# Splitting the block-compression matmuls by K/V group instead of by k and v

**Trace summary.** How to read it: one execution, slowest core, us unless ns; L and a number is a source line. 1 busy time by engine, 2 the same in 40 slices (tenths; PEclk the granted TensorE clock), 3 DMA queues, 4 the chain that set the end, 5 groups by cost and what they waited for, 6 DMA issues and landing times. The chain is left out here.

```text
span 2129.8 us, 37884 instructions
## 1 busy us (share of the span) xinstructions
PE 2003.9 (94%) x15428; PEld 1748.4 (82%) x15428; DVE 861.0 (40%) x1666; ACT 573.2 (27%) x1168; POOL 155.4 (7%) x214
## 2 busy tenths in 40 slices
PE   5899889999989699897999999999999999999997
PEld 4767666565665698876888889999999999999997
DVE  6233025555612267731222224554335434442444
ACT  5133146555502124421111112221111211211121
POOL 4000101100030033320000000000000000000000
PEclk8999959999989799998999999999999999999999
DMA  8422443000073511212222113211111111112112
GB/s 238 64 67 92 186 124 96 2 2 2 2 214 133 183 33 33 52 42 58 65 74 75 47 56 98 60 49 35 47 58 42 39 55 52 39 40 59 40 35 96
DMA packets 164648, 148.13 MB, mean 70 GB/s; under 512 B 7681, under 2 KB 152018, under 8 KB 163586
## 3 DMA queue, kind: packets, MB, share of 16 engines
q1 hardware_dynamic: 153444, 123.77, 19.2%
q0 software_dynamic: 6208, 17.67, 3.3%
q10 hardware_dynamic: 4864, 4.84, 0.9%
HBM read 120.54 MB, written 29.99 MB: 71 GB/s over the span
## 5 line engine op out<-in xcount | busy, mean ns | idle before, releaser
L246 PE MATMUL psum<-xgh,t_wh 128*128 128x344 f32 x1056 | 338.0, 320 | 0.0
L247 PE MATMUL psum<-xgl,t_wh 128*128 128x344 f32 x1056 | 337.3, 319 | 0.0
L248 PE MATMUL psum<-xgh,t_wl 128*128 128x344 f32 x1056 | 337.2, 319 | 0.0
L248 PEld LDWEIGHTS psum<-xgh,t_wl 128*128 128x128 f32 x1056 | 198.5, 188 | 0.0
L247 PEld LDWEIGHTS psum<-xgl,t_wh 128*128 128x128 f32 x1056 | 198.3, 188 | 0.1
L246 PEld LDWEIGHTS psum<-xgh,t_wh 128*128 128x128 f32 x1056 | 198.3, 188 | 0.1
L246 PE MATMUL psum<-hh,t_wh 128*128 128x344 f32 x528 | 168.7, 319 | 0.0
L247 PE MATMUL psum<-hl,t_wh 128*128 128x344 f32 x528 | 168.3, 319 | 0.0
L248 PE MATMUL psum<-hh,t_wl 128*128 128x344 f32 x528 | 168.0, 318 | 0.0
L246 PE MATMUL psum<-xh,t_wh 128*128 128x344 f32 x384 | 136.4, 355 | 1.7 <-DVE t_wl L488 1.7
L488 DVE TENSOR_TENSOR t_wl<-t_raw,t_wh 128x1024 fp32r<-128x1024 f32 x100 | 121.9, 1220 | 34.3 <-ACT t_wh L436 29.2
(11 more groups left out here) (420 smaller groups left out, 3671.6 us busy)
## 6 DMA issues: line engine op xcount, KB each, us to landing
t_raw<-in_w_gate SPq DMA_DIRECT2D x22, 512.0 KB, 3.8
t_raw<-in_w_up SPq DMA_DIRECT2D x22, 512.0 KB, 3.8
t_raw<-in_w_down SPq DMA_DIRECT2D x24, 384.0 KB, 3.4
cmp_pages<-in_cache_kv SPq DMA_DIRECT2D x64, 128.0 KB, 2.2
t_raw<-in_w_in SPq DMA_DIRECT2D x16, 512.0 KB, 5.3
raw_n<-in_w_in SPq DMA_DIRECT2D x24, 256.0 KB, 3.6
r_raw<-in_w_in SPq DMA_DIRECT2D x12, 512.0 KB, 4.0
xh_copy<-xh SPq DMA_DIRECT2D x1, 4128.0 KB, 12.7
```

Source lines behind the costliest of these rows:

```text
L246: pe.matmul(out, wh, xh, start=(first and k == 0), stop=False)
L247: pe.matmul(out, wh, xl, start=False, stop=False)
L248: mm = pe.matmul(out, wl, xh, start=False, stop=(last and k == n - 1))
```

**Old kernel.**

- median of 3 executions: 2138.02 us (2131.43 to 2141.82)
- profiled execution: 2131.43 us, span 2129.8 us
- mean granted clock of TensorE: 0.963
- TensorE matmul busy: 2003.9 us (94%)
- TensorE weight load busy: 1748.4 us (82%)
- VectorE / ScalarE / GpSimd busy: 861.0 / 573.2 / 155.4 us

**Reference program.**

```python
def compress_block(rows, w1, w2):
    h = jax.nn.gelu(jnp.einsum('bnjgd,jde->bnge', rows.astype(jnp.float32), w1.astype(jnp.float32)))
    return jnp.einsum('bnge,ef->bngf', h, w2.astype(jnp.float32))
...
    cmp_rows = kv_all[:, :, :2].reshape(B, n_cmp, CMP_BLOCK, 2, G, HD)
    ck = rms_norm(compress_block(cmp_rows[:, :, :, 0], phi_k_w1, phi_k_w2), k_cmp_g)
    cv = compress_block(cmp_rows[:, :, :, 1], phi_v_w1, phi_v_w2)
```

**Patch.** The two column halves of TensorE are now given to the two groups instead of to k and v. Each step issues eight matmuls with 64 moving columns instead of four with 128: for each n one per group, with the same 32x64 weights loaded into either half. All 64 steps of k come first, then the 64 of v. The leading piece has 72 steps instead of 80, and seven instead of six steps lie between the transposes of one sample. The hidden values now lie as (group x feature) partitions for k and for v, so that the second projection takes the 128x128 weights `w2` whole (one matmul instead of two for k, eight instead of sixteen for v).

```diff
-            for g in range(GROUPS):
-                act.activation(h[:, g, :].rearrange("p (x n) -> p n x", n=4), c.psum[:, 0:4, g * NPG:(g + 1) * NPG],
+            for kv in range(2):
+                act.activation(h[:, kv, :].rearrange("p (g n) -> p n g", n=4), c.psum[:, 0:4, kv * NPG:(kv + 1) * NPG],
                                ACT.Gelu_apprx_tanh).then_inc(S["h"], 1)
...
             def compress(first, last):
-                for kv, d in order[first:last]:
-                    if kv and d == 0:
+                for x in range(first, last):
+                    kv, d = divmod(x, HD)
+                    if x == HD:
                         pe.wait_ge(S["w1v"], 64)
                     w = w1v if kv else w1k
                     for n in range(4):
                         r32 = slice(32 * n, 32 * n + 32)
-                        pages = cmp_pages[r32, :, kv * P:(kv + 1) * P].rearrange("t x (g d) -> t g x d", g=GROUPS)[:, :, :, d]
-                        mm = pe.matmul(c.psum[kv * HD:(kv + 1) * HD, n, 0:2 * NPG], w[r32, d, :], pages,
-                                       start=(d == 0), stop=(d == HD - 1), skip_group_check=True)
+                        for g in range(GROUPS):
+                            mm = pe.matmul(c.psum[g * HD:(g + 1) * HD, n, kv * NPG:(kv + 1) * NPG], w[r32, d, :],
+                                           cmp_pages[r32, :, kv * P + g * HD + d], start=(d == 0), stop=(d == HD - 1), skip_group_check=True)
                     if d == HD - 1:
                         mm.then_inc(S["p1"], 1)
 
-            order = [(0, d) for d in range(HD - 16)]
-            order += [(kv, d + (HD - 16 if kv == 0 else 0)) for d in range(16) for kv in range(2)]
-            order += [(1, d) for d in range(16, HD)]
-            compress(0, 80)
+            compress(0, 72)
             for s in range(NS):
-                x = 80 + 6 * s
+                x = 72 + 7 * s
                 turn(s, 0)
                 compress(x, x + 2)
                 turn(s, 1)
                 compress(x + 2, x + 4)
                 turn_window(s)
-                compress(x + 4, x + 6)
+                compress(x + 4, x + 7)
                 if s % 2:
                     score(s - 1)
             pe.wait_ge(S["h"], 2)
-            for g in range(GROUPS):
-                mm = pe.matmul(c.psum[g * HD:(g + 1) * HD, 0, 0:NB], c.w2[0:HD, 0, 0:HD], h[0:HD, g, :], start=True, stop=True)
-            mm.then_inc(S["p2"], 1)
+            pe.matmul(c.psum[:, 0, 0:NB], c.w2[:, 0, :], h[:, 0, :], start=True, stop=True).then_inc(S["p2"], 1)
             for s in range(NS):
-                for g in range(GROUPS):
-                    at = (s % 4) * P + g * HD
-                    mm = pe.matmul(c.psum[0:32, 1 + s // 4, at:at + HD], h[HD:P, g, s * 32:(s + 1) * 32], c.w2[HD:P, 1, HD:P],
-                                   start=True, stop=True)
+                mm = pe.matmul(c.psum[0:32, 1 + s // 4, (s % 4) * P:(s % 4 + 1) * P], h[:, 1, s * 32:(s + 1) * 32], c.w2[:, 1, :],
+                               start=True, stop=True)
             mm.then_inc(S["p2"], 1)
```

**After the run.** The edit cost 0.78% of the run time.

| | before | changed |
|---|---|---|
| median | 2141.82 us (2131.43 to 2143.05, 5 runs) | 2154.48 us (2143.73 to 2165.66, 5 runs) |
| profiled execution / span | 2131.43 / 2129.8 us | 2153.18 / 2151.5 us |
| mean granted clock of TensorE | 0.963 | 0.955 |
| matmul records in the trace | 15428 | 16434 |

The ratio is 1.0078 (95% interval 1.0052 to 1.0103): the change makes the kernel slower by 0.8%. The medians of the table are 12.7 us apart, which is 0.6%; over all 24 recorded executions of the changed kernel the median is 2156.34 us (2143.73 to 2165.66).

A forecast was written before the change was run, and what follows sets the result against it. TensorE's compression, bound by its tiles, was taken to set the end. Gains of 4 us in the leading piece, 4.5 us over the samples and under 0.5 us at the second projection summed to 8 to 9 us: likeliest 2130 us, range 2120 to 2142.

The forecast's parts named there:

- Bound by its tiles, not by its instruction count: Compression on TensorE, alone from 597 us, later between page transposes: tiles set its time, not the number of instructions.
- a gain of 4 us from the leading piece: First 72 steps: up to 13 us less by columns, only 4 us taken because instruction stops would come more often.
- If time goes with columns, a record costs 13.5 ns: Leading steps: half-width records at about 13.5 ns, a step 0.22 us, 72 steps about 16 us plus low clock.
- The 3 us forecast for the low clock: First 72 steps: some 3 us added at the low clock to about 16 us of work.
- The way to the other side: Leading steps: instruction supply under DMA load sets the pace, 12 us more than the stage gains, 2146 us; slower 0.12.
- a gain of 4.5 us: Samples: bank evacuation limits transpose pitch, from 1.59 to about 1.35 to 1.42 us; 0.6 us a sample over eight.
- Under 0.5 us: Second projection behind the compression, 0.65 and 1.97 us busy before: a gain of under 0.5 us.

**Why the prediction was wrong.**

The forecast was 2130 us (2120 to 2142), 8 to 9 us less than before; the kernel took 2154.48 us, 12.7 us more than the 2141.82 us of before (ratio 1.0078).

**The main cause.** The leading piece, the first 72 steps, became bound by the supply of instructions. Its 1152 matmul records arrive in blocks of 128 (256 instructions with their weight loads, one 16 KB packet). A block is worked off in 2.6 us, but the next burst starts 7.3, 6.2, 5.4, 4.0, 4.0, 3.5 and 3.5 us after the last. The pauses grew from 3.1 to 22.4 us, and the piece from 32.6 to 45.9 us. That the number of instructions is enough for a loss is shown by the kernel before with each matmul cut in two and nothing else changed: its pauses were 14.7 us, its piece 50.3 us and the whole 2163.58 us against 2143.57 beside it (ratio 1.0112). That it is the arrival of blocks is shown by its first four bursts after a pause: they start within 0.3 us of the changed kernel's though they last half as long again. The Trainium skill, "Runtime: NRT & Kernel Launch", section "Instruction fetch mechanics", states that an engine's instructions are refilled in 16 KiB blocks of 256 while it runs; the trace agrees, with bursts of 128 records and 17 packets, 0.28 MB in all. The same section calls the cost of crossing a block "mostly hidden"; here 22.4 us of it stood on the path, and the measurement decides.

**"Bound by its tiles, not by its instruction count": the step that failed.** The prediction said this of the compression and took a gain of 4 us from the leading piece; the piece lost 13.3 us. It had seen a stop in the kernel before (2.09 us on the weight loads, 1.64 us on the matmuls) and said that twice the instructions would stop more often, but worked out no price for one. The trace of before held it: where k and v take turns, 128 records are issued in about 3.5 us, yet the starts after the two stops there, at 622.92 and 628.29 us, are 5.4 us apart. The last burst of the piece starts at 628.29 us before, with 640 records in the piece, and at 643.33 us after, with 1152 records and so four more blocks: 15.0 us later. Less the later start of the piece (1.1 us) and its shorter end (0.6 us), that is the 13.3 us. With k and v taking turns over 64 steps instead of 32, at the old number of matmuls, the piece kept its 32.6 us and the pauses doubled to 6.2 us: the leading piece of before already ended about when its last block arrived.

**"If time goes with columns, a record costs 13.5 ns": too low, and the lesser error.** Within a burst it was 18 ns: 128 records start in about 2.3 us (2.62 less the last one's 0.33). The burst at 609.56 us, at a granted clock of 0.50 (1.2 GHz), took 2.62 us, and that at 636.42 us, at 1.00 (2.4 GHz), took 2.57 us. A pace that hardly follows the clock is not that of the columns alone. So even without pauses the 72 steps would need about 21 us (1152 x 18 ns), not 16. The 3 us forecast for the low clock were not there: inside such a burst it cost 0.05 us. The busy part did shrink, by 6.0 us (from 29.5 to 23.5); the pauses grew by 19.3.

**The way to the other side was the one that happened.** The prediction named instruction supply under DMA load, with a stop of 2 us a block and 2146 us, and gave slower by over 0.5% a chance of 0.12. The stops were 0.9 to 6.8 us. Only part of them needs the load. With the page loads held back to the end of the piece, the pauses fell from 22.4 to 15.3 us; and from 613 us on, with nothing in the DMA queues but six instruction packets, a burst still started only every 3.45 to 4.0 us.

**The samples: right in kind, too large.** The forecast was a gain of 4.5 us, from transposes 1.35 to 1.42 us apart, set by the evacuation of the one PSUM bank that they share. Measured were 1.44, 1.50 and 1.59 us, 4.53 us a sample without scores against 4.79, or 2.1 us over eight. The stage gained 3.0 us; the rest is that the first sample of before had run at the low clock in part (5.82 us from its first transpose to that of the next, with 1.11 us for four transpose records instead of 0.66), and that of the changed kernel had not. The first two intervals were set by the evacuation as forecast: it ended at 645.92 us and the next transposes started at 646.06. The third was overlooked: three steps lie there, not two, and their 48 records took 1.10 us, so TensorE set that interval.

**The second projection: no gain.** Under 0.5 us was forecast and 0.02 us lost was measured: one full-width matmul (0.70 us) for two (0.65), and eight of 128 columns (1.93 us) for sixteen of 64 (1.97).

**What stays open.** The slower stretch after the recurrent mixer stood in 15 of 22 executions before and in 20 of 24 after, if the gap in the times marks it; that is too few to tell whether the change makes it more frequent. Why the packets of instructions start up to 4.9 us after the burst before when loads run, and what fills the 1.2 to 1.6 us between the end of a packet and its burst, no run here shows.

**What to carry to other kernels.**

Cutting matmuls smaller to fill more of the array buys columns with instructions: count the records of the stretch, divide by 128, and compare each block's working time with the interval between bursts (3.45 to 4.0 us here on idle queues, 5.4 to 7.3 us beside the heaviest loads). If pauses ended by "issue" already stand 128 records apart, more use of the array alone is likely to come back as longer pauses, as it did when more steps were mixed. Fewer or wider instructions, or moving some to a stretch that waits for something else, are the ways left to try; no run here tried them. Price a stop seen in the trace by what triggers it, a block of instructions, and not by how often it happened to show.

**What the runs showed of the hardware.**

- On queues that carried nothing else, the blocks of 256 TensorE instructions started 3.45 to 4.0 us apart: 1.0 to 1.4 us until the packet started, 0.9 to 1.5 us for the packet, 1.3 to 1.6 us until the burst. In the changed kernel it was 4.0 us beside loads of 233 to 236 GB/s and 5.4 to 7.3 us beside 298 to 385 GB/s, the packets starting later and taking no longer.
- Matmul records of 32x64 weights and 64 moving columns, alternating between the column halves, started every 18 ns at a granted clock of 0.50 as at 1.00. Without the alternation, 128 of them took 4.0 us at 0.50, and 32 took 1.12 us at 1.00.
